# Down-projection interleaved with the up-projection, ring slots freed place by place, and more weight units in flight

## The diff under test

The list of units is reordered: from the third iteration of the up-projection on, two down units follow each (DN0 and DN1 behind the third, and so on; one each behind the tenth and eleventh), and six are left for the end. TensorE takes them in that order, by the same matmuls. The six slots under `wh` and `wl` open in pairs, after KWN, V0 and V1. From the unit G4 to UP1v up to six units may be on the way, from UP2g on four.

```diff
-UNITS += [f"UP{j}{x}" for j in range(UPC) for x in "gv"] + [f"DN{m}" for m in range(UPC)]
+DOWN = {b: [2 * b - 4, 2 * b - 3] for b in range(2, 9)} | {9: [14], 10: [15], 11: range(16, 22)}
+for b in range(UPC // 2 + 1):
+    UNITS += [f"UP{j}{x}" for j in range(2 * b, 2 * b + 2) for x in "gv" if j < UPC] + [f"DN{m}" for m in DOWN.get(b, [])]
...
 AHEAD = 3
+MANY = {n: 6 for n in range(INDEX["G4"], INDEX["UP2g"])} | {n: 4 for n in range(INDEX["UP2g"], NU)}
...
-        V1_, TAB_, TREE_, PV_ = done("V1"), done("W1V3"), done("G5"), done("G15")
+        TAB_, TREE_, PV_ = done("W1V3"), done("G5"), done("G15")
...
-        spans += [(WH + 4 * K * i, (V1_, None)) for i in range(2 * WRING)]
+        spans += [(WH + 4 * K * (i % 2 * WRING + (i // 2 + 1) % WRING), (done(WIDE[i // 2 - WRING]), None))
+                  for i in range(2 * WRING)]
...
                     if n >= AHEAD:
-                        before = place[n - AHEAD]
+                        before = place[n - MANY.get(n, AHEAD)]
                         sp.wait_ge(w_in[before[0]], 16 * before[1])
...
+            def down(k):
+                w = unit(f"DN{k}")
+                if k % 2 == 0:
+                    pe.wait_ge(gg_ok, k // 2 + 1)
+                for h in range(2):
+                    ins = M.matmul(psum(DN_BANK)[COLS[h]], gg[:, k],
+                                   w[:, 4 * h:4 * h + 4].rearrange("p a b -> p (a b)"),
+                                   start=False, stop=(k == UPC - 1), skip_group_check=True)
+                ins.then_inc(w_done if k < UPC - 1 else dn_mm, 1)
+
             for b in range(UPC // 2):
...
-            for k in range(UPC):
-                w = unit(f"DN{k}")
...
+                for k in DOWN.get(b, []):
+                    down(k)
+
+
+            for k in DOWN[UPC // 2]:
+                down(k)
```

## The program it belongs to

```python
h = rmsnorm(x, norm_mix)
proj = h @ w_in                        # 512 tokens, 1024 wide
q, kc, vc, ksl, vsl, kwn, vwn, ng, u, ga, gb = split(proj)
y_a = nsa_attention(...)               # compressed, selected and window branches
y_b = s5_layer(u, ...)                 # diagonal SSM, then GLU
merged = sigmoid(ga) * (y_a @ w_proj_a) + sigmoid(gb) * (y_b @ w_proj_b)
x = x + merged @ w_out
h2 = rmsnorm(x, norm_ffn)
up = causal_dwconv(h2 @ w_up, conv_w, conv_b)      # w_up: 1024 x 5632, width 3
gate, val = split(up)
x = x + (silu(gate) * val) @ w_down                # w_down: 2816 x 1024
return rmsnorm(x, norm_final)
```

## Where the time went without the edit

| what | value |
|---|---|
| median of three runs | 285.05 us |
| profiled execution | 280.58 us, span 278.7 us (core 5) |
| spans of the eight cores | 273.7 to 278.7 us |
| granted TensorE clock, mean, core 5 | 0.985 |
| PE / DVE / ACT / POOL busy | 241.8 / 156.3 / 92.4 / 65.0 us |
| weights moved by the SyncE queue | 122 units of 512 KB, median 5.8 us from issue to landing |
| memory traffic | 70.54 MB read, 258 GB/s over the span |

### Its profile

One profiled execution on the slowest core, in us unless ns is written; L12 is line 12 of the kernel. 1 busy time (PEld: TensorE's weight loads), 2 busy tenths in 40 slices (PEclk: granted clock), 3 DMA queues, 4 the chain that ended last, 5 costly groups with the idle time before them and its releaser, 6 DMA issues.

```text
span 278.7 us, 9081 instructions; the slowest of 8 cores (273.7 to 278.7 us)
## 1 busy us (share of the span) xinstructions
PE 241.8 (87%) x3945; PEld 197.3 (71%) x3945; DVE 156.3 (56%) x411; ACT 92.4 (33%) x205; POOL 65.0 (23%) x119
## 2 busy tenths in 40 slices
PE   8979999999978898999999856979759777998763
PEld 8958778889967677776688656969659777943112
DVE  0489998999797579994321103138654582640003
ACT  4798357377321973232323610002000000020000
POOL 0058110405999200009995000000000000000000
PEclk9999999999989999999999999999997995998997
DMA  6999897986397898888889887879788779988851
GB/s 189 313 338 310 272 321 261 246 253 171 118 283 248 270 236 242 279 271 266 269 277 280 278 267 240 296 290 296 249 289 288 263 284 240 294 303 263 321 189 38
DMA packets 21915, 72.46 MB, mean 260 GB/s; under 512 B 2587, under 2 KB 5147, under 8 KB 21875
## 3 DMA queue, kind: packets, MB, share of 16 engines
q1 hardware_dynamic: 21587, 71.85, 80.2%
q10 hardware_dynamic: 288, 0.03, 0.1%
HBM read 70.54 MB, written 1.33 MB: 258 GB/s over the span
## 4 chain that ended last, share of the span: by engine, by line
PE 72%; DMA 10%; issue 8%; ACT 5%; DVE 3%; SPq 0%; DVEq 0%
PE bank L1054 20%; PE bank L784 11%; DMA w<-in_wst 7%; PE bank L756 6%; PE bank L758 6%; PE bank L757 6%; PE bank L970 5%; PE bank L962 4%; DMA x<-in_xT 3%; PE bank L815 3%; PE bank L978 3%; PE bank L1083 2%; PE bank L862 1%; ACT ttab L678 1%; PE bank L877 1%
## 5 line engine op out<-in xcount | busy, mean ns | idle before, releaser
L1054 PE MATMUL bank<-h,w 128*64 128x66 f32 x1408 | 48.3, 233 | 13.2 <-issue 12.7
L1054 PEld LDWEIGHTS bank<-h,w 128*64 128x64 f32 x1408 | 46.8, 148 | 14.5 <-issue 13.8
L756 PE MATMUL bank<-hh,wh 128*128 128x512 f32 x64 | 25.7, 402 | 1.5 <-DVE wl L1116 1.3
L1083 PE MATMUL bank<-w,gg 128*64 128x512 f32 x88 | 22.6, 641 | 4.0 <-DMA w<-in_wst 3.8
L784 PEld LDWEIGHTS bank<-hn,w 128*64 128x64 f32 x640 | 20.3, 137 | 7.5 <-issue 7.1
L757 PE MATMUL bank<-hl,wh 128*128 128x512 f32 x64 | 25.0, 390 | 0.0
L758 PE MATMUL bank<-hh,wl 128*128 128x512 f32 x64 | 24.9, 390 | 0.0
L784 PE MATMUL bank<-hn,w 128*64 128x66 f32 x640 | 22.2, 223 | 0.0
L743 ACT ACTIVATE sl<-cv 128x128 f32<-128x128 f32 x11 | 3.4, 310 | 54.6 <-DVE cv L1503 54.6
L1083 PEld LDWEIGHTS bank<-w,gg 128*64 128x64 f32 x88 | 7.3, 143 | 18.4 <-DMA w<-in_wst 11.9
L154 POOL TENSOR_TENSOR tmpg<-xo,mul 128x128 f32<-128x128 f32 x24 | 9.1, 406 | 33.2 <-DVE xo L1390 32.7
(11 more groups left out here) (249 smaller groups left out, 467.0 us busy)
## 6 DMA issues: line engine op xcount, KB each, us to landing
w<-in_wst SPq DMA_DIRECT2D x122, 512.0 KB, 5.8
x<-in_xT SPq DMA_DIRECT2D x4, 512.0 KB, 9.5
uo<-uo_scr SPq DMA_DIRECT2D x8, 156.0 KB, 3.8
pre<-in_pre SPq DMA_DIRECT2D x1, 1010.0 KB, 8.4
u_scr<-uraw SPq DMA_DIRECT2D x1, 880.0 KB, 4.1
uc<-u_scr SPq DMA_DIRECT2D x1, 880.0 KB, 11.0
mask<-in_mask SPq DMA_DIRECT2D x1, 528.0 KB
cst<-in_cst SPq DMA_DIRECT2D x1, 327.5 KB, 12.8
```

Of the source, the lines that this page charges most:

```text
L756: M.matmul(out, s_hi, m_hi, start=first, stop=False)
L1054: ins = M.matmul(out[cols, 0:NQ], w[:, k, cols], x_[:, NQ * k:NQ * k + NQ], start=(k == 0), stop=(k == KT - 1), skip_group_check=True)
L1083: ins = M.matmul(psum(DN_BANK)[COLS[h]], gg[:, k], w[:, 4 * h:4 * h + 4].rearrange("p a b -> p (a b)"), start=False, stop=(k == UPC - 1), ...
```

## Forecast, written ahead of the run

The prediction took the weight stream to bound the kernel behind the attention. Gains of about 4, up to 4 and about 3 us sum to 11; TensorE's limit, ring room and pauses leave 7: 285 to 278 us, range 272.5 to 284.

## On the chip

Change in run time: +1.5%.

The kernel with the change took 286.91 us (median of five runs, 285.04 to 289.2) beside 285.05 us for the kernel before in the same session (five runs, 281.73 to 289.18). The ratio is 1.015, 95% interval 1.009 to 1.021: slower, by 1 to 2%. Some executions of either kernel fall into a slower state of the chip with a lower granted clock, and each ratio in this document is of the other executions alone, so it is not the quotient of the two medians. The profiled execution took 289.2 us; its slowest core spans 287.4 us, the eight together 274.0 to 287.4 us. In each of the five runs the slowest core was core 6 or 7; the slowest of cores 0 to 5 spanned 277.3 to 281.5 us.

A forecast was written before the change was run, and what follows sets the result against it.

The forecast's parts named there:

- the start of the last stretch: Up-projection: its end was kept at 239.70 us, with 22 down units at 0.86 us after or between it.
- The kernel before is bound by its stream behind the attention: Behind the attention: landings of weight units, 1.8 to 1.9 us each, set the end, not TensorE's 0.86 us per unit.
- Slots that open one place at a time are worth about 4 us: First freed ring slots: two units or so get in earlier, at 1.8 us each, after a queue wait of 7.8 us.
- The bytes will come sooner, by about 11 us in all: Weight stream at three places: earlier slots, six in flight in the attention, four behind it; sum 11 us.
- The attention: Attention: six units in flight raise the DMA share from 0.83 towards 0.9 over 52 us, worth up to 4 us.
- the ring: Attention: whether the ring has room for six units in flight was called doubtful; that gain was up to 4 us.
- four behind it: Behind the attention: four units in flight raise the DMA share from 0.90 to perhaps 0.94 over 80 us, about 3 us.
- TensorE then becomes the limit, with the matmuls over at 258.6 us at the soonest: Up- and down-projection: matmuls end at 258.6 us at the soonest instead of 270.1 us, so at most 11.5 us can go.
- Busier DMA engines may lengthen TensorE's pauses in the up-projection and take some of the gain: Up-projection, TensorE busy 40.02 us in 53 us: longer pauses, with ring room, take an unsized part of the gain.
- The moved down units take nothing off TensorE, they only spread the demand: Up-projection: interleaved down units save TensorE nothing; the sums they wait for are ready an iteration earlier.
- At worst the rate is a limit of memory, each landing gets longer, the pauses of the up-projection grow and the time is 287 us: Eight cores share memory; up-projection pauses grow from about 1.3 to 2 us per iteration: 287 us; slower given 0.05.

## Review

### Why the prediction was wrong

The main cause of the outcome is the raised number of weight units on the way. Put alone into the kernel before, it made the kernel 3.5% slower (291.32 against 281.67 us, ratio 1.035, interval 1.023 to 1.046); with the interleaving and the opened slots alone, at three units on the way, the kernel was 1.4% faster than before on the same chip (276.88 us, ratio 0.986, interval 0.979 to 0.994). It fills the DMA engines (share 0.98 for 0.90 in the up-projection), and TensorE's own instruction blocks, 31 of them of 256 instructions each by the counts, come in over the same engines and come late. With the traffic of the last stages cut to 44 GB/s, 1054 matmuls ran for 37.42 us without one pause. What does the harm is not any raise: with four on the way behind the attention and three ahead of it the ratio was 0.987 (0.980 to 0.994), no better and no worse than with three throughout.

The step that failed is the start of the last stretch. The forecast took the moment at which TensorE reaches the up-projection from the kernel before as given. It moved from 183.2 to 190.4 us on the mean of the eight cores. 4.9 us of that came in the merge and output stages on all cores, where the pauses grew from 2.4 to 6.7 us a core; the other 2.3 us come from two cores with a low clock. On the other six cores the finished down-projection was copied only 1.2 us sooner than before (267.9 against 269.1 us), where 7 us were expected. And with the stream no longer last, nothing hid the two slow cores, which ended 5 us and more behind the rest.

Point by point:

- *The kernel before is bound by its stream behind the attention.* Right, though its last four landings took 5.1 to 5.7 us and not 5.3 to 5.7. With the interleaving alone, which takes 8 to 10 us of pauses from each core, the time stayed at 281.88 against 281.67 us, and landings still ended the chain.
- *Slots that open one place at a time are worth about 4 us.* Right, where the stream ends the kernel: added to the interleaving, with three units on the way, they took the time from 281.88 to 276.88 us on one chip, 5.0 us. The full change could not use them, as its stream no longer came last.
- *The bytes will come sooner, by about 11 us in all.* The direction was right and the size too small: on core 5 nothing is left to move by 251 us, where the last landing was at 266.58 us. The split over the stages was off. The attention gave next to nothing (264 against 260 GB/s): six in flight ran into the ring, as the forecast had feared, where the queue of core 5 waited up to 7.6 us for a slot; four behind it gave more than was counted (323 against 287 GB/s).
- *TensorE then becomes the limit, with the matmuls over at 258.6 us at the soonest.* The mechanism was right: no core waits for a landing behind the attention any more. The length came out by luck. From the last `h2` product, at 180.5 us on core 5, to the forecast 258.6 us are 78.1 us, and 79.9 us is the mean of the eight cores. But the 78.1 us were no lower bound: they held some 15 us of pauses of the kernel before, and with little traffic the same matmuls took 63.0 us at a clock of 1.00. In the full change the pauses of this stretch fell from 12.7 to 6.9 us a core, while the granted clock fell from 0.96 to 0.88, and the two nearly cancelled.
- *Busier DMA engines may lengthen TensorE's pauses in the up-projection and take some of the gain.* The danger was seen and put in the wrong place, as a small deduction without a number of its own. The pauses fell in the up-projection of the full change, since the interleaving covers them: two down units are 1.7 us of matmuls with few instructions, time in which the next block lands. Without that cover the up and output stages had 18.9 us of pauses a core, against 13.8 us before. In the merge and output stages nothing covers them; and that the units for the up-projection, with their deeper limit, are already on the way by then was overlooked.
- *The moved down units take nothing off TensorE, they only spread the demand.* Wrong: with three units in flight throughout, interleaving alone took the pauses of the up and output stages from 13.8 to 4.1 us a core.
- *At worst the rate is a limit of memory, each landing gets longer, the pauses of the up-projection grow and the time is 287 us.* The time was close, by another way. A unit did take longer to land (7.2 for 5.8 us), but the rate rose, by 36 GB/s, and the pauses grew in the merge and output stages, not in the up-projection.

What stays open: the full change was timed at 1.015 of the kernel before on one chip, where its cores had mean clocks of 0.90 to 0.96, and on cores 4 to 7 of another, which mostly kept mean clocks of 0.89 to 0.99, at 278.5 against 279.9 us. How much of the 1.5% belongs to the first chip's clock isn't settled; that most of the forecast 7 us was spent shows on both. A kernel that waits for landings hides a slow core: with the interleaving alone two cores at 0.88 reached the up-projection some 9 us after the rest and finished with them. One that TensorE ends doesn't: in the profiled execution of the full change cores 6 and 7, with mean clocks of 0.926 and 0.909, span 282.6 and 287.4 us, and the other six 274.0 to 277.3 us. Whether both raised limits together are worse than either alone is indicated by one comparison only. Not tried: the slots alone.

### What to carry to other kernels

Depth of prefetch isn't free: in this kernel the instructions of TensorE travel over the same DMA engines as the data, so a stream that was filled up past what the end of the kernel could use cost pauses in the stages with many small instructions. Raise the limit only where the stream, and not an engine, ends the stage, and check each stage ahead of it for later marks, as the transfers of the next stage are on the way by then. Work with few instructions per microsecond, put between stretches with many, covered the arrival of the next block (pauses 13.8 to 4.1 us a core). And a lower bound on an engine's time that is read from a busy kernel holds its pauses too: take them out before calling it a bound (78.1 us here, of which 63.0 us were needed).

### What the runs showed of the hardware

Two rows side by side, 187 to 240 us of the change with three in flight, core 0 and core 7 (columns: length, busy times of PE, PEld, DVE, ACT, POOL with counts, clock, DMA share, GB/s):

```profile
187.00:240.00 53.00, 47.47 (x1193) 39.26 (x1191) 28.81 (x74) 2.95 (x10) 0.00 (x0) 1.00 0.91 282
```

```profile
187.00:240.00 53.00, 52.52 (x1139) 45.68 (x1138) 29.37 (x76) 3.56 (x10) 0.00 (x0) 0.81 0.86 276
```

- A block of 256 instructions lasts TensorE 3.97 us in the up-projection at a granted clock of 1.00. On core 5 of the kernel before, with three weight units on the way, the next one is late by 0.86 to 2.8 us; with more on the way it is late by up to 3.9 us in the full change and up to 4.7 us where the raised limits stood alone. With 44 GB/s of traffic it is never late in the output and up-projection stages of any core.
- The granted clock went to 0.81 of full speed (2.4 GHz), above the lower level of 1.2 GHz, for 50 us and more on pairs of cores: in this execution on cores 2, 3, 6 and 7, while 0, 1, 4 and 5 stood at 1.00. The cores at 0.81 had 0 to 0.5 us of pauses in the output and up-projection stages, those at 1.00 had 4.8 to 7.2 us. With little traffic the matmuls from h2 to mg took 73.2 us at 0.81 and 61.8 us at 1.00, so at 0.81 a block lasts longer and leaves more time for the next to land. That fewer pauses bring the lower clock is not shown: with little traffic six cores had no pause in these stages and a clock of 1.00 from h2 to mg, and two had 0.81.
- Weight units took 7.2 us from issue to landing (median) in the change against 5.8 us before: a deeper queue bought 12% more bytes per microsecond in the up-projection and 24% more time to land for each unit.
